# Attention queries turned by block transposes and DMAs; the recurrent heads' low parts made on GpSimd

## The chip, the cores and the metric

The kernel runs on one core of one Trainium2 chip. A core has five engines with a queue of instructions each, worked off in program order: TensorE (PE: matrix products and transposes, from SBUF into the banks of PSUM), VectorE (DVE), ScalarE (ACT), GpSimd (POOL, which reads and writes SBUF alone) and SyncE (SP, here the queue that issues nearly all DMAs). They meet through semaphores. The metric is the device time of one execution in microseconds: 992.14 us, the median of 3 runs (991.68 to 992.31). The granted TensorE clock is 1.000 over the whole span of the profiled execution.

## The reference

One residual block of a streaming encoder on x of shape (1, 1024, 1024), float32:

```python
h = rms_norm(x, g_mix)
aq, ak, av, mq, mk, mv, mo, mi, mf = split(h @ w_in)
aq = rms_norm(aq per head of 64, q_gain)      # 8 query heads
ak = rms_norm(ak per head of 64, k_gain)      # 2 key heads, 4 query heads share one
att = sliding window attention, chunks of 64, window 128: softmax(aq.ak/8 - slope*dist, with a sink) @ av
mh = sigmoid(mo) * mLSTM(mq, mk, mv, gates)   # 4 recurrent heads, chunkwise, causal convolution on mq, mk
x = x + concat(rms_norm(att, g_att), rms_norm(mh, g_ml)) @ w_out
x = x + (silu(h2 @ w_gate) * (h2 @ w_up)) @ w_down,   h2 = rms_norm(x, g_ffn)
```

## The kernel before

The 1024 tokens are T = 8 tiles of 128 (P); the model width is K = 8 slices of 128; N = 512. Every large product is made of three: each factor is split into a high part (rounded to the matrix format) and a low part (the difference), and TensorE adds high x high, high x low and low x high (`three`, L878 to L880). So each new factor costs a rounding copy (high) and a subtraction (low) on other engines.

All engines walk one list of units U. U = T to 4T-1: projections of keys, values, gates and of the recurrent heads. U = 4T to 5T-1 (s = U - 4T = 0 to 7): the query projection of tile s, 24 products, and beside it the attention of earlier tiles. U = 5T to 7T-1: two output units per tile (`out_unit`: attention heads first, recurrent heads second). Then the feed-forward part, which is more than two thirds of the time.

The change lies in U = 4T to 5T and somewhat beyond. In iteration s:

- TensorE: the query product of tile s (in its middle the transposes of the probabilities of tile s-4, L1040), then `att_transposes(s-1)` (L1010: the four 128x128 blocks of the scaled queries qn, into bank 2), `att_scores(s-2)` (L1027), `att_values(s-4)` (L1065, into bank 2) and a sum of squares (L1000). The query product of unit U waits for the scaled queries of two units earlier (`qn_ready`), since it reuses their bank; the two halves of the first output unit wait for the last two.
- ScalarE: copies the probabilities' first half (L1536), then the turned queries out of bank 2 (L1544, with the query gain), squares the query product (L1470), makes the high part of the recurrent heads' outputs (L1554), query scales, high parts of the attention output (L1567, L1568), and the eight exponentials of tile s-2 (L1582).
- VectorE, in this order: the copy of the probabilities' second half (L1846), sums and reciprocal of tile s-3 (L1851, L1852), its scaling of the second half (L1855), sums of the query squares (L1836), the biased scores of tile s-2 (L2086), their maxima (L2096), two operations on 128x8 values (L2097, L2099), the query scale (L2104) and the scaled queries qn of tile s (L2107), the low part of the recurrent outputs of tile s-1 (L2116) and of the attention output of tile s-4 (L2124).
- GpSimd, in a loop over the weight slices n = 4K+s: it scales the first half of the probabilities of tile s-3 as soon as the reciprocal is there (L762), splits a slice of w_out (L735, L737, L739), and adds squares of the attention output (L768, L771).
- SyncE, in its own loop over n: weight slices, each waiting for the split two before it; stores and loads of the recurrent outputs, which are turned from token rows to feature rows through memory (`store_mh`, `load_mh`: VectorE turns each 32x32 block in place, L2042, and the four stores put the blocks where they belong); the two parts of the position bias, x for the residual (x1), and the row of feed-forward gains.

Names: `qn` scaled queries by token, `qT` by feature, `prob`/`pT` probabilities and their transposes, `dsum` their sums, `nmx` maxima, `actT_hi`/`actT_lo` high and low parts of what w_out is multiplied with, `mh` recurrent outputs, `kT` keys by feature, `mixb_ready`/`mixa_ready` the semaphores that tell that a tile's low parts are there.

## Time and profile before

| | |
|---|---|
| median of 3 runs | 992.14 us |
| profiled execution | 992.37 us, its span 990.6 us |
| TensorE busy | 983.1 us, 4816 products and transposes |
| VectorE busy | 652.9 us |
| GpSimd busy | 667.2 us |
| ScalarE busy | 422.9 us |
| mean DMA rate | 78 GB/s |

The span runs from the first to the last instruction; the execution's time has 1.8 us more around it. Busy is the sum over an engine's operations. An engine's row with a waiting time names in brackets the idle time before it and what ended it. An operation that is held up after its start shows as a longer duration, not as idle time.

### The profile page before, as it was taken

The page shows a single profiled execution, that of the slowest core. Times are in us where ns is not written, and L with a number is a line of the kernel's source. Part 1 is how long each engine was busy: PE and PEld are TensorE (multiplying, and loading weights), DVE is VectorE, ACT ScalarE, POOL GpSimd, SP SyncE. Part 2 cuts the span into 40 slices and gives each one's busy share as a digit, 9 for nine tenths or more (in the row PEclk, how much of TensorE's full clock was granted, in tenths as well). Part 3 has the DMA queues.
Part 4 walks back from the last instruction along what each step waited for, and adds up shares of the span by engine and source line. Part 5 has one row for each costly group of instructions (what it writes and reads, how often), then busy time and mean ns, then how long its engine had stood idle before and what let it go on. Part 6 is the DMA issues. An engine that isn't in the chain of part 4 may idle for free.

```text
span 990.6 us, 13176 instructions
## 1 busy us (share of the span) xinstructions
PE 983.1 (99%) x4816; PEld 814.8 (82%) x4816; DVE 652.9 (66%) x808; ACT 422.9 (43%) x868; POOL 667.2 (67%) x529
## 2 busy tenths in 40 slices
PE   9999999999999999999999999999999999999998
PEld 7898888878888888888888888888888888888887
DVE  5596345569843696958757485866748577674485
ACT  5542155467622665525243342524334352433440
POOL 0164466626784328978868777877877787887792
PEclk9999999999999999999999999999999999999999
DMA  8634435541321002121121121122112112112213
GB/s 294 211 85 81 110 79 138 138 164 33 108 65 32 22 22 85 54 64 43 43 86 44 43 73 55 43 60 68 43 43 85 43 43 80 48 42 62 78 58 134
DMA packets 103592, 76.87 MB, mean 78 GB/s; under 512 B 30696, under 2 KB 83944, under 8 KB 103528
## 3 DMA queue, kind: packets, MB, share of 16 engines
q1 hardware_dynamic: 102168, 75.00, 25.2%
q10 hardware_dynamic: 1360, 1.02, 0.4%
q8 instruction: 39, 0.64, 0.3%
q14 instruction: 25, 0.20, 0.1%
HBM read 68.15 MB, written 7.36 MB: 76 GB/s over the span
## 4 chain that ended last, share of the span: by engine, by line
PE 90%; DVE 3%; DMA 2%; ACT 1%; SPq 1%; issue 1%; POOL 0%; ACTq 0%; DVEq 0%
PE banks L878 29%; PE banks L880 28%; PE banks L879 28%; DMA x_in<-in_x 1%; PE banks L1065 1%; PE banks L891 1%; PE banks L968 1%; ACT prob L1582 1%; PE banks L1040 1%; PE banks L980 0%; DMA rstd_b<-rstd_rows 0%; PE banks L1027 0%; DMA rstd_rows<-rpadT 0%; PE banks L990 0%; PE banks L953 0%
## 5 line engine op out<-in xcount | busy, mean ns | idle before, releaser
L808 POOL TENSOR_TENSOR wr_lo<-wr_raw,wr_hi 128x512 fp32r<-128x512 f32 x231 | 319.0, 1412 | 27.1 <-ACT wr_hi L1394 21.9
L802 POOL TENSOR_TENSOR wr_raw<-wr_raw,wr_raw 128x512 f32<-128x512 f32 x132 | 193.6, 1471 | 132.3 <-PE banks L880 72.7
L878 PE MATMUL banks<-hf_hi,wr_hi 128*128 128x512 f32 x616 | 240.2, 390 | 0.0
L879 PE MATMUL banks<-hf_lo,wr_hi 128*128 128x512 f32 x616 | 239.8, 389 | 0.0
L880 PE MATMUL banks<-hf_hi,wr_lo 128*128 128x512 f32 x616 | 239.8, 389 | 0.0
L1394 ACT ACTIVATE wr_hi<-wr_raw 128x512 fp32r<-128x512 f32 x231 | 136.6, 625 | 165.0 <-POOL wr_raw L802 106.0
L2246 DVE TENSOR_TENSOR x<-banks,x 128x1024 f32<-128x1024 f32 x138 | 168.8, 1225 | 51.5 <-PE banks L880 35.2
L878 PE MATMUL banks<-w_hi,actT_hi 128*128 128x512 f32 (+1 forms) x384 | 147.1, 383 | 0.9 <-POOL w_lo L739 0.8
L880 PE MATMUL banks<-w_hi,actT_lo 128*128 128x512 f32 (+1 forms) x384 | 143.3, 373 | 0.0
L879 PE MATMUL banks<-w_lo,actT_hi 128*128 128x512 f32 (+1 forms) x384 | 143.0, 372 | 0.0
L878 PEld LDWEIGHTS banks<-hf_hi,wr_hi 128*128 128x128 f32 x616 | 115.7, 188 | 24.4 <-issue 0.4
L880 PEld LDWEIGHTS banks<-hf_hi,wr_lo 128*128 128x128 f32 x616 | 115.7, 188 | 24.0
L879 PEld LDWEIGHTS banks<-hf_lo,wr_hi 128*128 128x128 f32 x616 | 115.7, 188 | 23.8
L878 PE MATMUL banks<-wr_hi,af_hi 128*128 128x512 f32 x308 | 120.0, 390 | 0.2 <-DVE x L2246 0.2
L879 PE MATMUL banks<-wr_lo,af_hi 128*128 128x512 f32 x308 | 119.9, 389 | 0.0
L880 PE MATMUL banks<-wr_hi,af_lo 128*128 128x512 f32 x300 | 116.8, 389 | 0.0
L2140 DVE TENSOR_TENSOR af_raw<-banks,af_raw 128x512 f32<-128x512 f32 x33 | 22.8, 691 | 128.9 <-PE banks L880 128.9
L739 POOL TENSOR_TENSOR w_lo<-w_raw,w_hi 128x512 fp32r<-128x512 f32 (+1 forms) x48 | 62.0, 1298 | 56.0 <-ACT w_hi L1410 53.4
L2164 DVE TENSOR_TENSOR af_lo<-af_raw,af_hi 128x512 fp32r<-128x512 f32 x75 | 88.8, 1226 | 0.3
L878 PEld LDWEIGHTS banks<-w_hi,actT_hi 128*128 128x128 f32 x384 | 72.2, 188 | 14.8 <-issue 1.4
L880 PEld LDWEIGHTS banks<-w_hi,actT_lo 128*128 128x128 f32 x384 | 72.2, 188 | 12.9
L879 PEld LDWEIGHTS banks<-w_lo,actT_hi 128*128 128x128 f32 x384 | 72.3, 188 | 11.4
(206 smaller groups left out, 1201.5 us busy)
## 6 DMA issues: line engine op xcount, KB each, us to landing
wr_raw<-in_w_up SPq DMA_DIRECT2D x46, 256.0 KB, 3.2
wr_raw<-in_w_gate SPq DMA_DIRECT2D x44, 256.0 KB, 3.4
wr_raw<-in_w_down SPq DMA_DIRECT2D x44, 256.0 KB, 3.1
w_raw<-in_w_in SPq DMA_DIRECT2D x32, 256.0 KB, 3.6
x_in<-in_x SPq DMA_DIRECT2D x4, 1024.0 KB, 13.1
w_raw<-in_w_out SPq DMA_DIRECT2D x16, 256.0 KB, 2.7
x<-in_x SPq DMA_DIRECT2D x8, 512.0 KB, 6.1
out<-x SPq DMA_DIRECT2D x16, 256.0 KB, 2.1
```

The source lines that it names most:

```text
L739: nc.gpsimd.tensor_tensor(w_lo[:, ring, 0:width], w, w_hi[:, ring, 0:width].bitcast(F32), ALU.subtract).then_inc(w_ready, 1)
L802: nc.gpsimd.tensor_tensor(wr_raw[slot(q, f)][:, :], wr_raw[slot(q, a)][:, :], wr_raw[slot(q, b)][:, :], ALU.subtract).then_inc(wsum, 1)
L808: nc.gpsimd.tensor_tensor(wr_lo[s][:, :], wr_raw[s][:, :], wr_hi[s][:, :].bitcast(F32), ALU.subtract).then_inc(wf_lo, 1)
L878: nc.tensor.matmul(ps, x_hi, wh, start=first, stop=False, skip_group_check=more)
L879: nc.tensor.matmul(ps, x_hi, wl, start=False, stop=False, skip_group_check=more)
L880: return nc.tensor.matmul(ps, x_lo, wh, start=False, stop=last, skip_group_check=more)
L891: last = nc.tensor.transpose(bank[2 + b][:, j * P:(j + 1) * P], h2buf[t % 2][:, (4 * b + j) * P:(4 * b + j + 1) * P], ident[:, :])
L968: last = nc.tensor.matmul(bank[6 + i][:, value_region(pair)], scd[:, 2 * pair + i, :], mvx[:, t, 2 * pair + i, :], start=pair == 0, stop=t ...
L1394: nc.scalar.activation(wr_hi[s][:, :], wr_raw[s][:, :], ACT.Copy).then_inc(wf_hi, 1)
L2140: V_.tensor_tensor(dst[:, :], src[:, :], dst[:, :], ALU.add).then_inc(added, 1)
L2164: V_.tensor_tensor(af_lo[b][f][:, :], af_raw[b][f][:, :], af_hi[b][f][:, :].bitcast(F32), ALU.subtract).then_inc(act_lo_s, 1)
L2246: V_.tensor_tensor(xs, banks[first + h][:, :, :], xs, ALU.add).then_inc(down_add, 1)
```

## The change

The transposes of the queries leave TensorE. VectorE turns the 32x32 blocks of qn into a new tile `qturn`, SyncE stores them to memory in four DMAs and loads them as `qT` in two. The query gain, which ScalarE's copy applied, is folded into the keys' scaling. The blocks of qT come in another order, so the scores index them differently. The bias loads move up by one slice in SyncE's queue. The low part of the recurrent outputs moves from VectorE to GpSimd (`head_low`).

```diff
@@ SyncE
+            def store_queries(t):
+
+                sp.wait_ge(block_turned, 2 + t + 1)
+                blocks = q_dram[t:t + 1, :, :].rearrange("a (c j) (g n) -> g j (a c) n", j=32, n=32)
+                for g in range(4):
+                    sp.dma_start(blocks[g],
+                                 qturn[32 * g:32 * g + 32, :].rearrange("j (c n) -> j c n", n=32)).then_inc(block_stored, 16)
+
+            def load_queries(t):
+
+                sp.wait_ge(block_stored, 16 * (8 + 4 * (t + 1)))
+                if t >= 2:
+                    sp.wait_ge(s_kv1, t - 1)
+                for c in range(2):
+                    sp.dma_start(qT[t % 2][:, 2 * c:2 * c + 2, :].rearrange("p b (i n) -> p (b i) n", i=2),
+                                 q_dram[t:t + 1, :, c * CHUNK:(c + 1) * CHUNK].rearrange(
+                                     "a (k p) n -> p (a k) n", p=P)).then_inc(block_back[t % 2], 16)
...
+                if n == 4 * K + 3:
+
+                    sp.wait_ge(mh_ready, T)
+                    sp.wait_ge(num_done, T)
+                    for i, c in enumerate((C_FIRST, C_BIAS)):
+                        sp.dma_start(bias[:, i, :], consts[:, c:c + N]).then_inc(late_s, 16)
+                if 0 <= n - 4 * K - 3 < T:
+                    store_queries(n - 4 * K - 3)
+                    load_queries(n - 4 * K - 3)
...
                 if n == 4 * K + 4:
-
-                    sp.wait_ge(mh_ready, T)
-                    sp.wait_ge(num_done, T)
-                    for i, c in enumerate((C_FIRST, C_BIAS)):
-                        sp.dma_start(bias[:, i, :], consts[:, c:c + N]).then_inc(late_s, 16)
@@ GpSimd
+            def head_low(t):
+
+                pool.wait_ge(mh_back, 16 * (t + 1))
+                pool.wait_ge(mixb_hi, t + 1)
+                a = slice(t % 4 * P, (t % 4 + 1) * P)
+                nc.gpsimd.tensor_tensor(actT_lo[:, t // 4, 4:8, a],
+                                        mh[:, t, :].rearrange("p (k n) -> p k n", k=4),
+                                        actT_hi[:, t // 4, 4:8, a].bitcast(F32),
+                                        ALU.subtract).then_inc(mixb_ready, 1)
...
+                if 0 <= n - 4 * K - 1 < T:
+                    head_low(n - 4 * K - 1)
                 if 0 <= n - 4 * K - 4 < T:
                     add_squares(n - 4 * K - 4)
@@ TensorE
-            def att_transposes(t):
-                pe.wait_ge(qn_ready, t + 1)
...
             def att_scores(t):
 
-                pe.wait_ge(qT_ready, t + 1)
+                pe.wait_ge(block_back[t % 2], 16 * ((4, 3)[t % 2] + 2 * (t // 2 + 1)))
...
-                            last = nc.tensor.matmul(bank[4 + kv][:, o:o + P], q[rows, 2 * b + c2, :],
+                            last = nc.tensor.matmul(bank[4 + kv][:, o:o + P], q[rows, 2 * c2 + b, :],
...
-                pe.wait_ge(qT_ready, min(t + 4, T))
...
-                if 0 <= s - 1 < T:
-                    att_transposes(s - 1)
@@ ScalarE
-                if 0 <= s - 1 < T:
-                    tt = s - 1
-
-                    act.wait_ge(q_tp, tt + 1)
-                    if tt >= 2:
-                        act.wait_ge(s_kv1, tt - 1)
-                    nc.scalar.activation(qT[tt % 2][:, :, :], bank[2][:, :].rearrange("p (k n) -> p k n", k=4),
-                                         ACT.Copy, scale=cols[:, G_Q:G_Q + 1]).then_inc(qT_ready, 1)
@@ VectorE
                         step(V_.tensor_scalar(kT[:, CHUNK + b * N:CHUNK + (b + 1) * N], bank[2 + b][:, :],
-                                              cols[:, G_K:G_K + 1], None, ALU.mult))
+                                              cols[:, G_K:G_K + 1], cols[:, G_Q:G_Q + 1], ALU.mult, ALU.mult))
...
                     if s >= 1:
-                        dve.wait_ge(q_tp, s)
+                        dve.wait_ge(block_turned, 2 + s)
...
-                if 0 <= s - 1 < T:
-                    tt = s - 1
-                    dve.wait_ge(mixb_hi, tt + 1)
-                    dve.wait_ge(mh_back, 16 * (tt + 1))
-                    a = slice(tt % 4 * P, (tt % 4 + 1) * P)
-                    V_.tensor_tensor(actT_lo[:, tt // 4, 4:8, a],
-                                     mh[:, tt, :].rearrange("p (k n) -> p k n", k=4),
-                                     actT_hi[:, tt // 4, 4:8, a].bitcast(F32),
-                                     ALU.subtract).then_inc(mixb_ready, 1)
+                    dve.wait_ge(qn_ready, s + 1)
+                    dve.wait_ge(block_stored, 16 * (8 + 4 * s))
+                    V_.transpose(qturn[:, :],
+                                 qn[:, :, :, :].rearrange("p i g d -> p (i g d)")).then_inc(block_turned, 1)
```

VectorE's queue in iteration s = 5, from the maxima of tile 3's scores to the low part of tile 1's attention output; before:

```order
L2096 TENSOR_REDUCE nmx<-prob_138 128x8 [waits scores_evac]
L2097 TENSOR_TENSOR nmx<-nmx,nsink 128x8 [waits dve_step]
L2099 TENSOR_TENSOR esk<-sink_b,nmx 128x8 [waits scores_max]
L2104 TENSOR_SCALAR qscale<-qrs,rstd 128x8 [waits q_transposed,q_rs]
L2107 TENSOR_TENSOR qn<-banks,qscale 128x2x4x64 [waits query_scales]
L2116 TENSOR_TENSOR actT_lo<-mh,actT_hi 128x4x128 [waits mh_loaded_by_feature,mixb_hi]
L2124 TENSOR_TENSOR actT_lo<-banks,actT_hi 128x4x128 [waits mixa_hi]
```

and now:

```order
L2108 TENSOR_REDUCE nmx<-prob_138 128x8 [waits scores_evac]
L2109 TENSOR_TENSOR nmx<-nmx,nsink 128x8 [waits dve_step]
L2111 TENSOR_TENSOR esk<-sink_b,nmx 128x8 [waits scores_max]
L2116 TENSOR_SCALAR qscale<-qrs,rstd 128x8 [waits key_and_query_blocks_turned,q_rs]
L2119 TENSOR_TENSOR qn<-banks,qscale 128x2x4x64 [waits query_scales]
L2125 STREAM_TRANSPOSE qturn<-qn 128x512 [waits key_and_query_blocks_stored,qn_ready]
L2131 TENSOR_TENSOR actT_lo<-banks,actT_hi 128x4x128 [waits mixa_hi]
```

The subtraction L2116 has gone from its place behind the scaled queries, and the block transpose L2125, which waits for them, stands there.

GpSimd's queue for weight slice n = 4K+5 (tile 2's probabilities, tile 4's recurrent outputs, tile 1's squares); before:

```order
L762 TENSOR_TENSOR prob_137<-prob_137,dsum 128x512 [waits p_inverse_sum]
L735 TENSOR_TENSOR w_hi<-w_raw,cols 128x512 [waits raw_loaded1]
L737 TENSOR_TENSOR w_raw<-w_raw,cols 128x512 [waits w_hi_done]
L739 TENSOR_TENSOR w_lo<-w_raw,w_hi 128x512 [waits w_gained]
L768 TENSOR_TENSOR sqb<-sqb 128x256 [waits sqa_done]
L771 TENSOR_TENSOR sqb<-sqb 128x128 [waits sqa_half]
```

and now:

```order
L784 TENSOR_TENSOR prob_137<-prob_137,dsum 128x512 [waits p_inverse_sum]
L757 TENSOR_TENSOR w_hi<-w_raw,cols 128x512 [waits raw_loaded1]
L759 TENSOR_TENSOR w_raw<-w_raw,cols 128x512 [waits w_hi_done]
L761 TENSOR_TENSOR w_lo<-w_raw,w_hi 128x512 [waits w_gained]
L792 TENSOR_TENSOR actT_lo<-mh,actT_hi 128x4x128 [waits mixb_hi,mh_loaded_by_feature]
L800 TENSOR_TENSOR sqb<-sqb 128x256 [waits sqa_done]
L803 TENSOR_TENSOR sqb<-sqb 128x128 [waits sqa_half]
```

The subtraction L792 stands between the slice's low part and the squares.

SyncE's queue from the last store of the recurrent outputs; before:

```order
L605 DMA mh_by_feature<-mturn 32x16x32 x3
L656 DMA w_raw<-in_w_out 128x512 [waits w_ready]
L614 DMA mh<-mh_by_feature 128x4x128 [waits mh_loaded_by_feature,ssb_done,mh_blocks_stored]
L656 DMA w_raw<-in_w_out 128x512 [waits w_ready]
L669 DMA bias<-consts 128x512 [waits num_done,mh_ready]
L669 DMA bias<-consts 128x512
L673 DMA x_116<-in_x 128x1024 [waits ssb_done]
```

and now:

```order
L605 DMA mh_by_feature<-mturn_111 32x16x32 x3
L665 DMA bias_134<-consts 128x512 [waits num_done,mh_ready]
L665 DMA bias_134<-consts 128x512
L639 DMA queries_by_feature<-qturn_144 32x16x32 [waits key_and_query_blocks_turned]
L639 DMA queries_by_feature<-qturn_144 32x16x32 x3
L648 DMA qT0_135<-queries_by_feature 128x4x64 [waits key_and_query_blocks_stored]
L648 DMA qT0_135<-queries_by_feature 128x4x64
L683 DMA w_raw_54<-in_w_out 128x512 [waits w_ready]
L614 DMA mh_115<-mh_by_feature 128x4x128 [waits mh_loaded_by_feature,ssb_done,mh_blocks_stored]
L639 DMA queries_by_feature<-qturn_144 32x16x32 [waits key_and_query_blocks_turned]
```

The bias stands ahead of the first weight slice, and each further weight slice stands behind one tile's stores and loads.

## Rows read from the trace of the kernel before

**Rows 1.** The page, busy time and share of each engine.

```profile
PE 983.1 (99%) x4816; PEld 814.8 (82%) x4816; DVE 652.9 (66%) x808; ACT 422.9 (43%) x868; POOL 667.2 (67%) x529
```

**Rows 2.** Waits of TensorE, 215 to 330 us: total, times, longest (us).

```profile
PE banks L1065 <- ACT qT L1544: 1.6, 1, 1.6
```

**Rows 3.** Timeline of TensorE: start us, us, engine, line, operation, out<-in, count.

```profile
238.40 0.60 PE L1010 MATMUL banks<-ident,qn 128*128 128x128 f32 x4
238.93 1.16 PE L1027 MATMUL banks<-kT,qT 64*128 64x128 f32 x16
...
247.76 0.60 PE L1010 MATMUL banks<-ident,qn 128*128 128x128 f32 x4
```

**Rows 4.** Timeline of VectorE over one round; in brackets idle time before.

```profile
229.46 0.20 DVE L1852 RECIPROCAL dsum<-dsum 128x8 f32<-128x8 f32 x1
...
230.97 0.69 DVE L1836 TENSOR_REDUCE qss<-pq 128x8 f32<-128x512 f32 x1 [0.59 <-ACT pq L1470]
...
234.15 0.65 DVE L2097 TENSOR_TENSOR nmx<-nmx,nsink 128x8 f32<-128x8 f32 x1
234.83 0.65 DVE L2099 TENSOR_TENSOR esk<-sink_b,nmx 128x8 f32<-128x8 f32 x1
235.41 0.22 DVE L2104 TENSOR_SCALAR qscale<-qrs,rstd 128x8 f32<-128x8 f32 x1
235.66 0.69 DVE L2107 TENSOR_TENSOR qn<-banks,qscale 128x512 f32<-128x512 f32 x1
236.27 0.68 DVE L2116 TENSOR_TENSOR actT_lo<-mh,actT_hi 128x512 fp32r<-128x512 f32 x1
236.87 0.68 DVE L2124 TENSOR_TENSOR actT_lo<-banks,actT_hi 128x512 fp32r<-128x512 f32 x1
...
238.36 0.20 DVE L1852 RECIPROCAL dsum<-dsum 128x8 f32<-128x8 f32 x1
```

**Rows 5.** Timeline of GpSimd over the same round.

```profile
229.74 1.54 POOL L762 TENSOR_TENSOR prob<-prob,dsum 128x512 f32<-128x512 f32 x1 [2.64 <-DVE dsum L1852]
...
233.48 1.29 POOL L739 TENSOR_TENSOR w_lo<-w_raw,w_hi 128x512 fp32r<-128x512 f32 x1
234.73 0.73 POOL L768 TENSOR_TENSOR sqb<-sqb 128x256 f32<-128x256 f32 x1
...
238.65 1.55 POOL L762 TENSOR_TENSOR prob<-prob,dsum 128x512 f32<-128x512 f32 x1 [2.64 <-DVE dsum L1852]
```

**Rows 6.** VectorE's 128x512 block transposes: count, ns min/median/max, first and last start.

```profile
L2042 DVE STREAM_TRANSPOSE mturn<-mh x8: 696/711/712, 138.4 to 193.4; 128x512 f32<-128x512 f32 x8
```

**Rows 7.** Timeline of SyncE's DMA issues around 196 us.

```profile
194.13 1.95 SPq L605 DMA_DIRECT2D mh_by_feature<-mturn  x4
...
197.61 0.38 SPq L614 DMA_DIRECT2D mh<-mh_by_feature  x1
...
198.64 1.82 SPq L669 DMA_DIRECT2D bias<-consts  x2
```

**Rows 8.** Tile mh_by_feature, stores and loads: from issue to landing.

```profile
DMA to landing us min/median/max: 1.7/2.5/4.1
```

**Rows 9.** Timeline of VectorE: first tile's queries, scores and reciprocal; scaled queries of tiles 3, 7.

```profile
196.04 0.69 DVE L2107 TENSOR_TENSOR qn<-banks,qscale 128x512 f32<-128x512 f32 x1
...
205.37 1.28 DVE L2086 TENSOR_TENSOR prob<-banks,bias 128x512 f32<-128x512 f32 x2
...
211.66 0.20 DVE L1852 RECIPROCAL dsum<-dsum 128x8 f32<-128x8 f32 x1
...
217.39 0.69 DVE L2107 TENSOR_TENSOR qn<-banks,qscale 128x512 f32<-128x512 f32 x1
...
253.91 0.69 DVE L2107 TENSOR_TENSOR qn<-banks,qscale 128x512 f32<-128x512 f32 x1
```

**Rows 10.** Timeline of TensorE: first scores; the product behind the last scaled queries.

```profile
203.36 1.16 PE L1027 MATMUL banks<-kT,qT 64*128 64x128 f32 x16
...
254.65 0.50 PE L878 MATMUL banks<-w_hi,actT_hi 128*128 128x512 f32 x1
```

More of the change, by code:

```diff
@@ L241, in hymba_block @@
         pT1, e = place("pT1", [P, 8, P], at=e)
+        qturn, e = place("qturn", [P, N], at=e)
         qT, prob, pT = [qT0, qT1], [prob0, prob1], [pT0, pT1]
@@ L342, in hymba_block @@
         sc_done = sem("sc_done")
-        key_turned = sem("key_blocks_turned")
-        key_stored = sem("key_blocks_stored")
-        key_back = [sem(f"keys_loaded_by_token{i}") for i in range(2)]
+        block_turned = sem("key_and_query_blocks_turned")
+        block_stored = sem("key_and_query_blocks_stored")
+        block_back = [sem(f"keys_by_token_then_queries_by_feature_loaded{i}") for i in range(2)]
         d_exp = sem("d_exp")
@@ L362, in hymba_block @@
         qn_ready = sem("qn_ready")
-        q_tp = sem("q_transposed")
         mh_turned = sem("mh_blocks_turned")
@@ L366, in hymba_block @@
         mh_back = sem("mh_loaded_by_feature")
-        qT_ready = sem("qT_ready")
         mixb_hi = sem("mixb_hi")
@@ L551, in hymba_block @@
         key_dram = nc.dram_tensor("keys_by_token", [S, 2 * P], F32, kind="Internal").ap()
+        q_dram = nc.dram_tensor("queries_by_feature", [T, N, P], F32, kind="Internal").ap()
         nm_dram = nc.dram_tensor("nm_rows", [T, MH * P], F32, kind="Internal").ap()
@@ L617, in store_keys @@
             def store_keys(p):
-                sp.wait_ge(key_turned, p + 1)
+                sp.wait_ge(block_turned, p + 1)
                 blocks = key_dram.rearrange("(c j) (p g i) -> p g j c i", j=32, p=2, i=32)
@@ L622, in store_keys @@
                     sp.dma_start(blocks[p, g],
-                                 kturn[p][32 * g:32 * g + 32, :].rearrange("q (c i) -> q c i", i=32)).then_inc(key_stored, 16)
+                                 kturn[p][32 * g:32 * g + 32, :].rearrange("q (c i) -> q c i", i=32)).then_inc(block_stored, 16)
             def load_keys(t):
                 if t == 0:
-                    sp.wait_ge(key_stored, 16 * 8)
+                    sp.wait_ge(block_stored, 16 * 8)
                 if t >= 2:
@@ L631, in load_keys @@
                 sp.dma_start(kw[t % 2][:, :, :].rearrange("p h d -> p (h d)"),
-                             key_dram[t * P:(t + 1) * P, :]).then_inc(key_back[t % 2], 16)
+                             key_dram[t * P:(t + 1) * P, :]).then_inc(block_back[t % 2], 16)
+            def store_queries(t):
[12 more added lines that the diff above has]
+                                     "a (k p) n -> p (a k) n", p=P)).then_inc(block_back[t % 2], 16)
             for n in range(K, NS):
@@ L1001, in att_sumsq @@
                                  stop=True).then_inc(ssa_mm, 1)
-            def att_transposes(t):
-                pe.wait_ge(qn_ready, t + 1)
-                if t >= 4:
-                    pe.wait_ge(mixa_ready, t - 3)
-                blocks = bank[2][:, :].rearrange("p (b c i n) -> p b c i n", b=2, c=2, i=2)
-                for i in range(4):
-                    last = nc.tensor.transpose(blocks[:, i // 2, :, i % 2, :],
-                                               qn[:, i, :, :].rearrange("p a b -> p (a b)"), ident[:, :])
-                last.then_inc(q_tp, 1)
             def att_scores(t):
-                pe.wait_ge(qT_ready, t + 1)
+                pe.wait_ge(block_back[t % 2], 16 * ((4, 3)[t % 2] + 2 * (t // 2 + 1)))
                 if t >= 1:
@@ L1937, in _ @@
                         dve.wait_ge(qk_ready, 3 + p)
-                        V_.transpose(kturn[p][:, :], qkT[:, 2 + p, :]).then_inc(key_turned, 1)
+                        V_.transpose(kturn[p][:, :], qkT[:, 2 + p, :]).then_inc(block_turned, 1)
                 if U == 2 * T + 3:
@@ L1978, in _ @@
                     V_.tensor_tensor(enm[:, :], bank[6][:, 0:32], bg[:, 0:32], ALU.subtract).then_inc(enm_arg_ready, 1)
-                    dve.wait_ge(key_stored, 16 * 8)
+                    dve.wait_ge(block_stored, 16 * 8)
                     step(V_.memset(cst[:, :, :], 0.0))
@@ L2023, in _ @@
                     if s < T - 1:
-                        dve.wait_ge(key_back[s % 2], 16 * (s // 2 + 1))
+                        dve.wait_ge(block_back[s % 2], 16 * (s // 2 + 1))
                         V_.tensor_tensor(kw[s % 2][:, :, :], kw[s % 2][:, :, :],
```

## The prediction

> **What bounds the kernel now.** I read the page first: TensorE is busy 983.1 of 990.6 us [rows 1]. So a microsecond off TensorE's queue is a microsecond off the total, and one in which it waits is one more, unless a wait takes back what was saved. The list of waits of the stretch in which the change lies (215 to 330 us) comes next: TensorE waits there once, 1.6 us, for the queries that ScalarE copies out of a bank [rows 2]. Then the timelines of that stretch, one engine at a time. On TensorE a tile's four query transposes start at 238.40, the scores at 238.93, the next tile's transposes at 247.76 [rows 3]: a round is 9.36 us, of which the transposes hold 0.53.
>
> VectorE's round is read from reciprocal to reciprocal (L1852): 229.46 to 238.36, 8.90 us [rows 4]. VectorE is thus only 0.46 us per tile faster than TensorE, less than the 0.53 that TensorE is to lose. And its round holds waits that are not for semaphores: L2097, 128x8 values, takes 0.65 us and ends at 234.80, 0.03 after GpSimd's L739 ended (233.48 + 1.29); L2099, as small, takes 0.65 and ends 0.02 after L768 (234.73 + 0.73) [rows 4, 5]. These operations read two small tiles in SBUF and stand still while a GpSimd operation runs; between two GpSimd operations that follow each other directly, one of them gets through. L2107 and L2124, with an operand in PSUM, run their 0.6 to 0.7 regardless.
>
> The Trainium skill ("SBUF — State Buffer", section "SBUF: two separate sides") says that the pair of ports which VectorE and GpSimd share is locked for a whole instruction by the one that starts first, and that an operation of VectorE with two SBUF inputs takes part. The two L rows agree to 0.03 us. If the pair were shared by bandwidth instead, a new operation on GpSimd would hold up VectorE hardly at all, and the result would be that of the third case below; by the rule it is the forecast.
>
> **The change part by part.** Times are those of the profiled execution (992.37 us); the median of the runs is 992.14, so what I add, I add to the median.
>
> *TensorE, removed.* Eight groups of four transposes, 0.53 each by the start of what follows [rows 3]: 4.24 us at most. The wait of 1.6 [rows 2] goes as well, but the attention values then wait for ScalarE's copy of the probabilities, which stands right ahead of the query copy in the same queue. How much of the 1.6 that leaves no row tells: 0 to 1.6, I take half, 0.8, and need it for a rival only.
>
> *ScalarE, removed.* Eight query copies. ScalarE is the releaser of no other long wait of TensorE; nothing directly.
>
> *VectorE.* Per tile a subtraction goes that took 0.60 (L2116 to L2124, 236.27 to 236.87 [rows 4]). A 128x512 block transpose comes, 0.71 by the eight of the same shape [rows 6], and it waits for the end of the scaled queries ahead of it (0.69 and a hand-over of 0.06, where the next operation used to start after 0.61). From the scaling L2107 to the reciprocal the round had 235.66 to 238.56, 2.90; now 2.90 + 0.14 + 0.11 = 3.15.
>
> *GpSimd.* One 128x512 subtraction per tile, between L739 and L768. The nearest row is L739, the same form: 1.29, or 1.25 from start to start when the next follows directly (233.48 to 234.73 [rows 5]). GpSimd has room (it idles 2.64 us before its next round [rows 5]), so it costs nothing there. It costs on VectorE. Call R the end of the reciprocal (229.66). GpSimd starts its round then, because it waits for just that result: L739 runs from R + 3.82 to R + 5.11, the new subtraction to R + 6.36, L768 to R + 7.05. VectorE reaches L2097 at R + 3.82 to 3.90 if it has no idle time (230.97 to 234.15 is 3.18; ahead of 230.97 stand 0.59 of idle time, and back-to-back starts overlap by 0.08). That is a tie with the start of L739 to within 0.1 us. If L2097 gets in ahead, L2099 stands until R + 5.11 and L2104 until R + 6.36, and with 0.06 for the hand-over the scaling starts at R + 6.42. Then the round is 6.42 + 3.15 = **9.57 us**. If L739 gets in ahead, each of the three is caught one operation later, L2104 behind L768, and the scaling starts at R + 7.11 and the round is **10.26**. Both are more than TensorE's new 9.36 - 0.53 = 8.83, so VectorE becomes the bound, and TensorE waits for its results.
>
> *DMA path of the first tile.* SyncE's queue has the two bias loads (1.82) moved ahead of the query stores. The last store of the recurrent outputs is issued from 194.13 for 1.95, so the stores of tile 0 start at 196.08 + 1.82 = 197.90 [rows 7]. The turned tile is ready by then (196.04 + 0.69 + 0.06 + 0.71 = 197.50 [rows 9]). From the first of four stores to past the wait for their landing it took 3.48 (194.13 to 197.61 [rows 7]): 201.4, and 0.2 for the bias bytes ahead of them. Two loads at 0.4 each, then a landing. For loads of 256-byte pieces there is no row; stores in 128-byte pieces and loads in 512-byte pieces of this layout took 1.7 to 4.1, median 2.5 [rows 8]. I take the median, as pieces of both sizes are in it: 201.6 + 0.8 + 2.5 = 204.9, bounds 204.1 and 206.5. TensorE reaches the scores of tile 0 at 203.36 - 2 x 0.53 = 202.3 [rows 10], so it waits 2.6 us, and with 1.16 for the scores and two hand-overs the biased scores start at 206.2 instead of 205.37 [rows 9, 10].
>
> The Trainium skill ("DMA: Bandwidth & Descriptors", section "Specifications") sets 512 B as the least piece for full rate. By it the 256-byte loads land at the pace of the slower rows, about 1 us later, and the sum would end 1 us higher; the median above leans on rows that hold both sizes.
>
> *The sum.* R of tile 0 was 211.86 (L1852 at 211.66 [rows 9]); it comes 0.85 later: 212.7. The scaling of tile 3 is at R + 6.42 = 219.1 (before 217.39). To R of tile 1: 3.15 without L2124's 0.60, which that round lacks: 221.7. Three rounds of 9.57 give R of tile 4 at 250.4, and the scaling of tile 7 at 256.8, where it was at 253.91: 2.9 late. TensorE waits for just that one in the middle of its first output unit; the row after it starts 0.74 behind it (254.65 [rows 9, 10]). So the whole queue behind is 2.9 later, less 0.5 for the last transposes, plus about 0.3 for the rounds with output units in which GpSimd still has one new subtraction (bounds 0 and 0.7): **+2.7 us**. Behind that TensorE has no idle time that could take the delay up: 983.1 busy leaves 7.5 in all, 1.6 of it the wait above. Result: 992.14 + 2.7 = **994.8 us**, own range 993.7 to 996.8 (landing -0.8 or +1.6, last term -0.3 or +0.4).
>
> Other edits: the second factor on the key scaling has its operand in a column already there, same 128x512 pass; the later query round trips (0.75 + 0.71 + 3.5 + 0.8 + 2.5 = 8.3 us from the scaling to the scores) lie beside two rounds; the loads of x and g_row, which follow the second tile's in SyncE's queue, delay the third tile's by what they take to land. Up to 4.5 us of that are covered (the third rival below works it out), and an excess would cost once.
>
> **Rivals.**
> - *Every small operation caught* (round 10.26). For: the tie; nothing in the rows decides it. The first round has no L768 behind the new subtraction, so it loses 0.2, the three after it 0.69 each, and the last scaling 0.69: 3.0 us more, 997.8. Own range 996.7 to 999.8.
> - *VectorE isn't held longer* and TensorE stays the bound. Price: -4.24 - 0.8 + 2.6 = -2.4, so 989.7; -5.0 (987.1) if the first queries come back before 202.3. Own range 987 to 992. For it: VectorE had 0.59 of idle time in its round, and the blocked time is only some 0.9 of 8.90 (0.65 twice, less 0.2 each for work as small as L2104's). Against: the order on GpSimd is fixed and starts with R, so the new 1.25 us fall on L2099 or L2104 every time.
> - *The round trip decides.* VectorE wants the scores of a tile 2 x 9.57 - 6.42 + 1.26 = 14.0 us after its scaling; less 1.2 for the scores, 12.8. So it decides from a trip of 12.8 us on, against 8.3 worked out. For: SyncE's queue also holds weight loads that wait for GpSimd (L739 two weight slices earlier, which ends before the tile's scaling). At 15 us it is 1.1 per round, five rounds: 1000.
>
> **How the numbers follow.** Forecast 0.38, every operation caught 0.30, VectorE not held 0.25, round trip 0.07. About 0.2%, 2 us, is what a measurement of this kernel can tell from no change: below 990.2 is faster, above 994.1 slower. Of the third case 0.17 lies below 990.2 and 0.08 above; of the forecast 0.09 lies below 994.1. So faster 0.17, same 0.17, slower 0.66. The range 989.0 to 999.2 leaves out the lower part of the third case (0.09), the top of the second (0.05) and most of the round trip (0.05).
>
> **What would show it.** The distance of VectorE's reciprocals between tiles 1 and 4: 9.5 to 9.6 (forecast), 10.2 to 10.4, or 8.9 and less. L2099's and L2104's successors (they move by twelve lines) at 1.2 us each, ending with GpSimd's two subtractions. TensorE's waits: some 2.6 us ahead of the first scores, some 2 to 3 ahead of the second half of the first output unit. The landing of the query loads at 2.5 us. The forecast is wrong if the small operations keep their 0.65 us, if TensorE's rounds fall to 8.8, or if the first queries are back by 202.

## The result, and the profile after

The changed kernel takes 1000.81 us (median of 4 runs, 1000.31 to 1001.37) against 992.01 (991.68 to 992.31) for the kernel before on the same chip: a ratio of 1.0088, 95% interval 1.0076 to 1.0100. It is slower by 0.9%, as predicted, but that is 8.8 us instead of 2.7: the forecast of 994.8 is 6.0 too low, and the result lies outside the range. The profiled execution took 1001.37 us, its span 999.5.

The page's busy times, the answer to [rows 1]:

```profile
PE 984.1 (98%) x4784; PEld 814.4 (81%) x4784; DVE 659.0 (66%) x808; ACT 418.3 (42%) x860; POOL 677.6 (68%) x537
```

The 32 transposes are gone (4816 to 4784), yet TensorE is busy 1.0 us longer. The list of its waits, 185 to 310 us (total, times, longest), where [rows 2] had one of 1.6, says the first half of why:

```profile
PE banks L1050 <- DMA qT<-queries_by_feature: 8.3, 2, 4.8
PE banks L912 <- DVE qn L2119: 2.1, 1, 2.1
```

TensorE waits twice for queries on their way through memory (ahead of the scores of the first and the third tile) and once for the last scaled queries. The windows say the second half. Columns: stretch and length, busy time of PE, PEld, DVE, ACT, POOL with instructions, TensorE's granted clock as a share of full speed, DMA share, GB/s. The stretch of the change as a whole, first before, then after:

```profile
186.00:300.00 114.00, 112.24 (x730) 92.25 (x729) 78.78 (x147) 61.30 (x220) 71.09 (x70) 1.00 0.29 93
```

```profile
186.00:300.00 114.00, 103.68 (x656) 83.95 (x655) 80.82 (x143) 55.94 (x208) 72.30 (x70) 0.96 0.46 121
```

and after, the places at which the clock is not full:

```profile
206.00:208.00 2.00, 2.00 (x11) 1.54 (x8) 1.23 (x2) 0.00 (x0) 0.00 (x0) 0.50 1.02 201
208.00:210.00 2.00, 2.00 (x8) 1.56 (x7) 1.86 (x6) 0.45 (x3) 0.00 (x0) 0.69 0.07 11
226.00:228.00 2.00, 1.94 (x18) 1.71 (x20) 0.00 (x0) 0.00 (x0) 1.84 (x3) 0.57 0.72 120
...
264.00:266.00 2.00, 2.00 (x6) 1.54 (x5) 1.93 (x5) 0.00 (x0) 0.55 (x1) 0.50 0.73 126
```

Idle time in the stretch grew from 114 - 112.24 = 1.76 to 114 - 103.68 = 10.32 us, 8.6 more. Behind each of the three waits the clock stands at 0.50, the 1.2 GHz level, for a while; TensorE counts as busy there, but its 128x512 products start 0.43 us apart instead of 0.23. Busy time times (1 - clock), summed over the eight windows under 1.00, is 5.0 us. So 8.6 + 5.0 - 4.24 for the transposes = 9.4, less 0.7 of idle time that the stretch ahead of 186 us has less: 8.7 of the span's 8.9.

What VectorE does in a late round, the answer to [rows 4]. In brackets, here as below, idle time and what ended it:

```profile
245.09 0.20 DVE L1864 RECIPROCAL dsum<-dsum 128x8 f32<-128x8 f32 x1
...
249.25 1.17 DVE L2109 TENSOR_TENSOR nmx<-nmx,nsink 128x8 f32<-128x8 f32 x1
250.46 1.21 DVE L2111 TENSOR_TENSOR esk<-sink_b,nmx 128x8 f32<-128x8 f32 x1
251.59 0.78 DVE L2116 TENSOR_SCALAR qscale<-qrs,rstd 128x8 f32<-128x8 f32 x1
252.40 0.69 DVE L2119 TENSOR_TENSOR qn<-banks,qscale 128x512 f32<-128x512 f32 x1
...
255.12 0.20 DVE L1864 RECIPROCAL dsum<-dsum 128x8 f32<-128x8 f32 x1
...
261.73 0.69 DVE L2119 TENSOR_TENSOR qn<-banks,qscale 128x512 f32<-128x512 f32 x1
```

and GpSimd beside it, the answer to [rows 5]:

```profile
249.11 1.29 POOL L761 TENSOR_TENSOR w_lo<-w_raw,w_hi 128x512 fp32r<-128x512 f32 x1
250.36 1.28 POOL L792 TENSOR_TENSOR actT_lo<-mh,actT_hi 128x512 fp32r<-128x512 f32 x1
251.60 0.74 POOL L800 TENSOR_TENSOR sqb<-sqb 128x256 f32<-128x256 f32 x1
```

L2109 starts 0.14 after L761 and ends 0.02 after it (250.42 to 250.40); L2111 ends 0.03 after L792, L2116 0.03 after L800. In this round all three are caught, as in the second case of the prediction; the scaled queries start at 252.40, 7.11 after the reciprocal's end. No other round has all three caught. Reciprocals start at 213.08, 223.78, 234.91, 245.09 and 255.12: rounds of 10.70, 11.13, 10.18 and 10.03.

The first two are longer for another reason, which SyncE's issues show:

```profile
209.26 0.93 SPq L648 DMA_DIRECT2D qT<-queries_by_feature  x2
210.23 0.50 SPq L683 DMA_DIRECT2D w_raw<-in_w_out  x1
210.78 2.13 SPq L695 DMA_DIRECT2D x<-in_x  x4
212.96 0.58 SPq L696 DMA_DIRECT2D g_row<-in_g_ffn  x1
213.57 4.82 SPq L639 DMA_DIRECT2D queries_by_feature<-qturn  x4
222.31 0.93 SPq L648 DMA_DIRECT2D qT<-queries_by_feature  x2
```

The loads of x and g_row (five of 128x1024 f32, 2.6 MB) stand right ahead of the third tile's query stores. The turned tile is ready at 211.34 (L2125 at 210.63 for 0.71), but SyncE is still issuing these loads and starts the stores 2.2 later. From the first store to past the wait for their landing it took 213.57 to 222.31, 8.74 us, where [rows 7] had 3.48. Two engines wait for that:

```profile
222.39 0.71 DVE L2125 STREAM_TRANSPOSE qturn<-qn 128x512 f32<-128x512 f32 x1 [1.86 <-DMA queries_by_feature<-qturn]
226.06 1.90 PE L1050 MATMUL banks<-kT,qT 64*128 64x128 f32 x16 [4.85 <-DMA qT<-queries_by_feature]
```

VectorE's next block transpose can't overwrite `qturn` before the store has landed, and TensorE waits 4.85 us. The third tile's trip, scaling to scores, is 209.90 to 226.06: 16.2 us, over the 12.8 that the prediction gave as the point from which the trip decides.

The Trainium skill ("DMA: Bandwidth & Descriptors", section "Queues, rings and completion order") says that each DMA engine consumes descriptors in the order of its ring. The store behind 2.6 MB of loads agrees: 8.74 us instead of 3.48, though this row alone can't tell order in the ring from a shared rate.

### The profile page after: what moved, and what is told of

Read it like the earlier page. It is cut to its first block, busy times and chain, and to the rows that moved or that the text cites. A ratio compares the mean times of both kernels' runs of the same rounds, so it can differ in the third digit from the quotient of the medians.

```text
span 999.5 us, 13157 instructions
## 1 busy us (share of the span) xinstructions
PE 984.1 (98%) x4784; PEld 814.4 (81%) x4784; DVE 659.0 (66%) x808; ACT 418.3 (42%) x860; POOL 677.6 (68%) x537
## 4 chain that ended last, share of the span: by engine, by line
PE 92%; DVE 3%; DMA 2%; SPq 2%; issue 1%; ACT 0%; DVEq 0%
PE banks L912 28%; PE banks L914 28%; PE banks L913 28%; PE banks L967 2%; PE banks L971 1%; PE banks L976 1%; DMA queries_by_feature<-qturn 1%; SPq L639 1%; PE banks L925 1%; PE banks L1002 1%; PE banks L1087 1%; PE banks L1050 1%; PE banks L1014 0%; PE banks L1063 0%; PE banks L1024 0%
## 5 line engine op out<-in xcount | busy, mean ns | idle before, releaser
L761 POOL TENSOR_TENSOR w_lo<-w_raw,w_hi 128x512 fp32r<-128x512 f32 (+1 forms) x48 | 62.5, 1308 | 55.4 <-ACT w_hi L1430 52.9
```

What stands on the lines that cost most here:

```text
L761: nc.gpsimd.tensor_tensor(w_lo[:, ring, 0:width], w, w_hi[:, ring, 0:width].bitcast(F32), ALU.subtract).then_inc(w_ready, 1)
```

## The experiments

Times are medians; each ratio is to runs of the kernel before on the same chip (its medians there 991.94 to 992.19). A difference between two experiments is one of medians; where the intervals of the two ratios overlap, the text says so.

**The loads of x and g_row, taken apart.**

```diff
-                    for t in range(4):
-                        sp.dma_start(x1[:, t, :], x_t[t]).then_inc(x1_s[0], 16)
+                if 0 <= n - 4 * K - 4 < 4:
+                    t = n - 4 * K - 4
+                    sp.dma_start(x1[:, t, :], x_t[t]).then_inc(x1_s[0], 16)
+                if n == 4 * K + 8:
                     sp.dma_start(g_row[:, :], g_ffn[0:1, :].to_broadcast([P, D])).then_inc(gf_s, 16)
```

> The changed kernel, but SyncE issues the four x loads one per weight slice, each behind a tile's query loads, and the g_row load after them, instead of all five behind the second tile's. Theory (VectorE's chain sets the end, and the loads lengthen it): the third tile's store no longer takes 8.7 us to its landing but some 3.5 to 5; TensorE's wait of 4.85 ahead of the third tile's scores goes or falls below 1.5, with its fall of the granted clock; VectorE's first two rounds, 10.70 and 11.13, come to about 10.0, so the last scaled queries are 1.8 earlier, and the time falls by 1.8 to about 999.0, not by the whole wait. Rival (each wait of TensorE counts by itself): 4.85 and its slow stretch go, about 994.5. Rival (the loads were not the cause of the late store): no change, 1000.8.

996.45 us (995.13 to 997.47), ratio 1.0043 (1.0028 to 1.0058): 4.4 less, more than the theory's 1.8 and less than the rival's 6.3. The four executions fall in two pairs: 995.13 and 995.64 with a mean granted clock of 0.998, 997.26 and 997.47 with 0.997 and 0.995; the rows here are of the one of 995.13. The third tile's store now took 211.92 to 216.63, 4.7 us; the wait of 4.85 is gone. VectorE's rounds are 8.75, 9.35, 9.35, 9.35. That they fell below 10.0 is what I had not expected; VectorE and GpSimd in one of them:

```profile
245.09 0.17 DVE L2111 TENSOR_TENSOR nmx<-nmx,nsink 128x8 f32<-128x8 f32 x1
245.29 1.13 DVE L2113 TENSOR_TENSOR esk<-sink_b,nmx 128x8 f32<-128x8 f32 x1
246.35 1.33 DVE L2118 TENSOR_SCALAR qscale<-qrs,rstd 128x8 f32<-128x8 f32 x1
247.71 0.69 DVE L2121 TENSOR_TENSOR qn<-banks,qscale 128x512 f32<-128x512 f32 x1
```

```profile
245.11 1.30 POOL L763 TENSOR_TENSOR w_lo<-w_raw,w_hi 128x512 fp32r<-128x512 f32 x1
```

The first small operation (L2111 here) now starts 0.02 ahead of GpSimd's L763 and takes 0.17. The scaling comes 247.71 - 241.28 = 6.43 after the reciprocal's end: the forecast's case, to 0.01. In the round shown of the changed kernel the tie was lost because VectorE had to wait for the query squares: the row L1848 starts at 246.08, 0.03 after ScalarE has made them and 0.99 after the reciprocal's start; in the experiment it is 0.85. In the round ahead of it, which begins with the reciprocal at 234.91, the same wait is long enough to be seen as idle time:

```profile
237.17 0.69 DVE L1848 TENSOR_REDUCE qss<-pq 128x8 f32<-128x512 f32 x1 [1.33 <-ACT pq L1490]
```

ScalarE squares the query product as soon as TensorE has it, and TensorE was late by then. So the late DMA cost twice: in its own two rounds (10.70 + 11.13 against 8.75 + 9.35, 3.7), and in the two rounds behind, one with this wait of 1.33 and one with the lost tie (0.8 + 0.7).

**The clock: products in the waits.**

```diff
             def att_scores(t):
+                if t == 0:
+                    keep_warm(3, 4, 3)
+                    keep_warm(1, 2, 3)
+                if t == 2:
+                    keep_warm(5, 4, 3)
+                    keep_warm(1, 1, 3)
...
+                    if j == 0 and part == 1:
+                        keep_warm(2, 4, 3)
...
```

> The changed kernel, with products of ones added on TensorE into a bank that is free there, just ahead of its three waits (about 3.0, 4.5 and 1.7 us of them, a little less than each wait). They compute nothing that is used. Theory (the granted clock falls because TensorE stands still): the granted clock stays at 1.00 from 200 to 270 us, the scores of the first and third tile take 1.16 instead of 1.52 and 1.90, the 1.6 behind the last wait go, and the time falls by 1.6 (last wait alone) to 2.7 (the scores too, which VectorE waits for): 998.1 to 999.2. Rival (the clock falls for another reason, or costs nothing): 1000.8 or, by products that overrun the waits, up to 0.6 more.

The arguments are a count, a width in 128 columns and the bank, which is free there. 998.67 us (998.53 to 999.76), as the theory has it: 2.1 less, with no window under 1.00, and the first scores in 1.16. The intervals of the ratios just overlap (1.0054 to 1.0084 here), the executions don't. Of the 5.0 us of lost work only these 2.1 came back. On top of the first experiment, without those of the third tile, whose wait is gone there:

> The kernel with the x loads one per weight slice (996.45 us), and products of ones on TensorE in its first and third wait (3.0 and 1.7 us of them; they compute nothing that is used). Theory (what is left between that kernel and the forecast of 994.8 is the fall of the granted clock): the clock stays at 1.00, the first scores take 1.16, and the time is 994.3 to 995.3. Rival (the fall costs nothing, since VectorE is the bound): 996.0 to 996.9.

995.29 us (994.76 to 995.37), ratio 1.0030 (1.0018 to 1.0041): 1.2 less than without the products, no window under 1.00; the intervals overlap, and the 1.2 is not clear of the first experiment's spread. With the loads apart and the clock held, the kernel is within 0.5 us of the forecast, and its last scaling at 257.26 (forecast 256.8). Part of that is luck: R of the first tile came at 214.03 instead of 212.7, 1.3 late, and each of the four rounds behind it was 0.2 shorter than forecast.

**Each half of the change alone.** First the query path alone, the subtraction back on VectorE behind the block transpose:

> The changed kernel, with the low part of the recurrent outputs back on VectorE, behind the block transpose: the query path alone is changed. Theory (GpSimd's new subtraction holds the small operations): the scaling comes 6.0 after the reciprocal as before instead of 7.1, then 2.90 + 0.71 + 0.14 to the next, so rounds of 9.75 instead of 10.0 where no DMA is late, the last scaling 0.3 to 1.2 earlier, and 999.6 to 1000.5. Rival (the round trip of the queries sets the rounds, not VectorE's own queue): 10.0 as they are, the same time. Rival (the subtraction on GpSimd holds nobody): rounds longer by the 0.6 that VectorE takes back, five of them, 1003.8.

999.36 us (997.83 to 999.79), ratio 1.0069 (1.0052 to 1.0086): just under the theory's 999.6 and not apart from the changed kernel by the intervals. The late third store is still there (waits of 3.57 and 3.04 for queries). What the rows do show is the hold: the scaling comes 6.02 after the reciprocal's end (245.54 to 251.56), as in the kernel before (238.56 to 244.58). Then the subtraction alone, in the kernel before:

> The kernel before, with the low part of the recurrent outputs on GpSimd, at the place that the change gives it: the other half of the change alone. TensorE still turns the queries. Theory (the new subtraction holds VectorE's small operations): the scaling comes 6.4 or 7.1 after the reciprocal instead of 6.0, and 2.3 instead of 2.9 lie behind it, so VectorE's round is 8.75 to 9.45 and TensorE's 9.36 stays the bound: 992.0, up to 993 with the last scaling. VectorE is to show small operations of 1.1 to 1.3 us. Rival (this half is what costs): rounds of 10, 995 or more. Rival (nobody is held): 0.5 to 1 faster, since VectorE's last round is shorter by 0.6.

998.66 us (998.41 to 998.71), ratio 1.0066 (1.0051 to 1.0081). My theory was wrong by 6 us, and so was the rival's reason: the rounds are 9.3. GpSimd, SyncE and VectorE show it:

```profile
198.73 1.29 POOL L770 TENSOR_TENSOR actT_lo<-mh,actT_hi 128x512 fp32r<-128x512 f32 x1 [9.36 <-ACT actT_hi L1566]
```

```profile
203.51 0.34 SPq L656 DMA_DIRECT2D w_raw<-in_w_out  x1
203.95 0.86 SPq L669 DMA_DIRECT2D bias<-consts  x2
```

```profile
209.53 1.29 DVE L2098 TENSOR_TENSOR prob<-banks,bias 128x512 f32<-128x512 f32 x2 [4.80 <-DMA bias<-consts]
```

The new subtraction waits for ScalarE's high part, the split of the next weight slice stands behind it on GpSimd, a weight load in SyncE's queue waits for that split (issued at 203.51; 198.03 before), and the bias loads stand behind the weight load. If so, the change's other edit, the bias ahead of that weight load, is what covers it:

> The kernel before with the subtraction on GpSimd, as tried alone (998.66 us, where VectorE waited 4.80 us for the bias, whose loads stood in SyncE's queue behind a weight slice that waited for GpSimd), and the bias loads one slice earlier, as the change has them. Theory (the 6.7 us were the late bias, with TensorE's wait of 3.94 and its slow stretch): they go, VectorE's rounds are about 9.3, under TensorE's 9.36, and the time is 992.0 to 993.5. Rival (the subtraction's hold on VectorE is the larger part): 995 or more.

993.91 us (993.30 to 994.55), ratio 1.0018 (1.0009 to 1.0027): 4.75 of the 6.7 were the late bias. Left are 1.7 us for the subtraction itself, 0.4 over the theory: the last scaling is at 255.44 instead of 253.91, by the held operations: rounds of 9.30 instead of 8.90, and the last scaling 7.10 after the reciprocal's end instead of 6.44.

**Another place for the subtraction.** It stands ahead of the scaling of the probabilities, alone, then with the loads apart, then also with the bias between the first tile's stores and loads:

```diff
+                if 0 <= n - 4 * K - 2 < T:
+                    head_low(n - 4 * K - 2)
                 if 0 <= n - 4 * K - 3 < T:
                     normalise(n - 4 * K - 3)
...
-                if 0 <= n - 4 * K - 1 < T:
-                    head_low(n - 4 * K - 1)
```

> The changed kernel, with GpSimd's new subtraction moved from behind the slice's low part to the start of the next round, ahead of the scaling of the probabilities, where GpSimd waits 1 to 2.6 us for VectorE's reciprocal anyway. Theory (it costs by its place, beside VectorE's small operations): the scaled queries come about 6.0 instead of 7.1 after the reciprocal, rounds about 9.1 to 9.3 instead of 10.0 from the fourth tile on, the last scaling 2.5 to 4 earlier, the third wait of TensorE falls below 1 us, and the time is 996.0 to 998.5. Rival (held by the subtraction wherever it stands, or the rounds are set by DMAs): 1000.8 within 0.5.

998.97 us (997.75 to 999.97): 1.8 less, short of what the theory wanted; the intervals of the ratios overlap (1.0054 to 1.0084 here), the executions don't. The first two rounds are still long (10.17 and 11.86, the loads); the two behind them are 9.59 and 8.93, and TensorE's third wait is gone.

> The changed kernel with two edits tried one at a time before: the x loads one per weight slice, and GpSimd's new subtraction ahead of the scaling of the probabilities. Theory (two causes that add: the late third store and the held operations): VectorE's rounds 8.9 to 9.2, the last scaling 1.5 earlier than with the x loads alone, TensorE's third wait under 1 us and without its 1.3 of slow products, so 992.5 to 994.5. Rival (either edit already removes the same wait, they don't add): 996, as with the x loads alone. Rival (TensorE's bound shows through): 990 or less.

992.92 us (992.44 to 994.32), ratio 1.0012 (1.0003 to 1.0021): the two edits at least add (7.9 less, where 4.4 and 1.8 make 6.2). Rounds are 8.89, 8.91, 8.80, 8.80, and the clock stays at 1.00 over waits of 3.16 and 1.19.

> As the one before it, and the two bias loads issued between the first tile's query stores and loads instead of ahead of the stores. Theory (the first trip is long because the bias bytes, 512 KB, stand ahead of the stores in the DMA queues): the stores start 0.9 earlier and land some 1 to 2 us sooner, TensorE's wait ahead of the first scores falls from 3.7 to 1.5 to 2.7, and the time by 0.7 to 1.5 from the kernel without this edit. Rival (the bias bytes then delay the query loads by as much, or the bias itself is late for VectorE): no change within 0.5.

991.25 us (990.82 to 992.10), ratio 0.9992 (0.9982 to 1.0002): 1.7 less than without the last edit, and not to be told from the kernel before. But TensorE's first wait only fell from 3.16 to 2.85; the second tile's wait for its queries, 1.19 in the kernel without the edit, went.

**The tie by itself.** Tiny clears, once on GpSimd (`memset` of one value per partition, behind `normalise`), once on VectorE (behind its scaling):

> The changed kernel, with two tiny clears (one value per partition, about 0.1 us each, of a tile that nothing reads) added on GpSimd behind its scaling of the probabilities: more work, 0.2 us later. Theory (the rounds are 10.0 because L2109 comes 0.14 us after the start of L761, a tie lost): VectorE now gets L2109 in ahead, in 0.17 to 0.2 us instead of 1.17, the scaling comes 6.6 instead of 7.1 after the reciprocal, rounds of about 9.55 instead of 10.0 to 10.2 from the third tile on, so the last scaling is about 1 earlier and the time 999.3 to 1000.2. Rival (the rounds are set by DMAs or by GpSimd's sum of work): 1000.8, or up to 1 us slower.

1001.04 us (999.43 to 1003.63; the rows are of the execution of 1003.63): no gain. The clears moved GpSimd by only 0.07, VectorE again came late from the wait for the squares, and the tie was lost once more (L2113 at 251.36, L762 at 251.34).

> The kernel with the x loads one per weight slice (996.45 us; in its profile VectorE gets L2111 in 0.02 us ahead of GpSimd's L763 in every round, rounds of 9.35), with two tiny clears on VectorE (one value per partition, of a tile that nothing reads) behind its scaling of the probabilities: VectorE reaches the small operations 0.1 to 0.2 us later. Theory (who is first of the two decides, by hundredths): the tie is now lost in every round, the first small operation takes 1.2 instead of 0.17, the scaled queries come 7.1 instead of 6.4 after the reciprocal, rounds of 9.9 to 10.2 instead of 9.35, three of them and the last scaling: 2 to 3 us more, 998.0 to 999.5. Rival (the added work counts as itself): 0.2 per round, 997.4 at most.

996.15 us (994.16 to 997.78) against 996.45: no difference in the time. In two rounds the tie flips, where the theory had it in every round; VectorE, then GpSimd:

```profile
235.21 1.29 DVE L2114 TENSOR_TENSOR nmx<-nmx,nsink 128x8 f32<-128x8 f32 x1
```

```profile
235.21 1.28 POOL L764 TENSOR_TENSOR w_lo<-w_raw,w_hi 128x512 fp32r<-128x512 f32 x1
```

Both start at the same printed time here, and in another round, at 225.83, they do too and the operation takes 0.17: closer than 0.01 us the rows don't tell who is first. Two rounds become 10.02, but the round at 225.83 and the last scaling keep the tie, and the first scores ran at full clock in this profile (1.16 instead of 2.02), so R of the first tile is 0.73 earlier: the last scaling is only 0.8 later. The flip is shown, its price in the total is not.

**The hand-over at the last scaled queries.** The second half of the first output unit goes into a bank that is free, so it need not wait; in the changed kernel, and in the best one so far:

```diff
-                        pe.wait_ge(qn_ready, T - 1 + part)
+                        pe.wait_ge(qn_ready, T - 1)
...
+                    if (j, part) == (1, 1):
+                        pe.wait_ge(qn_ready, T)
+                    ps = bank[3 if (j, part) == (0, 1) else part][:, :]
...
```

> The changed kernel with that last edit alone: the second half of the first output unit in another bank. Theory (the sum of the prediction: what TensorE loses is handed over at the last scaled queries): the wait of 2.06 and the 1.6 of slow products behind it go, 997.2, up to 999 where VectorE is then late for the probabilities of the last tiles. Rival (the time is lost elsewhere, in the two waits for the queries): 1000.8, TensorE just waits a little later.

> The kernel with the x loads one per slice, the subtraction early and the bias behind the stores (991.25 us), and the second half of the first output unit put into a bank that is free then, so that it does not wait for the last scaled queries. Theory (that wait, 1.47 us, is all that this end of VectorE's chain costs): it goes, nothing else is late (the last queries have some 3 us to spare on their trip), and the time is 989.8 to 990.6, faster than the kernel before. Rival (VectorE's chain is late for what comes behind, too): the wait comes back at the probabilities of the last tiles, 991.0 to 991.5.

1001.19 us (1001.05 to 1001.41) and 991.84 (991.02 to 993.23): nothing gained in either. The wait for qn is gone from both lists, and another stands there. Of the first kernel, then of the second:

```profile
PE banks L1087 <- ACT pT L1559: 1.2, 2, 1.0
```

```profile
PE banks L1088 <- ACT pT L1560: 1.2, 2, 1.0
```

TensorE now waits for probabilities, which come out of the same chain. In the changed kernel the slow stretches also grew: 0.50 in each of the windows from 206 to 212 and from 226 to 232 us. How much of the missing gain is this and how much the new wait stays open there. In the second kernel no window is under 1.00, so there it is the new wait.

**One held operation less.** In the kernel of 991.25 us ScalarE makes the query scale:

```diff
+                    nc.scalar.activation(qscale[:, :], qrs[:, :], ACT.Copy,
+                                         scale=rstd[:, s:s + 1]).then_inc(q_scale, 1)
...
-                    V_.tensor_scalar(qscale[:, :], qrs[:, :], rstd[:, s:s + 1], None, ALU.mult).then_inc(q_scale, 1)
...
```

> The kernel with the x loads one per slice, the subtraction early and the bias behind the stores (991.25 us), and the query scale (128x8 values, 0.77 us in its rounds because a GpSimd operation holds it) made by ScalarE behind its inverse root instead of by VectorE. Theory (VectorE's chain is the bound of this stretch): the scaled queries come about 5.3 instead of 6.1 after the reciprocal, the wait of 1.47 ahead of the second half of the first output unit falls below 0.8, TensorE's waits fall by 0.7 to 1.5 in all, and the time is 989.8 to 990.6. Rival (TensorE's own round of 8.8 is the bound by now, and only the first trip is lost): 991.0 to 991.6.

990.82 us (988.86 to 991.83), ratio 0.9986 (0.9977 to 0.9995): between the theory's 990.6 and the rival's 991.0, and below both kernels, though by less than the 0.2% that one measurement can tell. Its whole stretch, and its only wait:

```profile
186.00:300.00 114.00, 111.71 (x707) 91.08 (x706) 78.70 (x139) 59.37 (x220) 82.17 (x78) 0.99 0.51 130
```

```profile
PE banks L1051 <- DMA qT<-queries_by_feature: 2.3, 1, 2.3
```

Idle time is 2.29 us, nearly that of the kernel before, all of it the first tile's trip; the scaled queries no longer hold TensorE.

## Why the prediction missed

Right, and to what size:

- *TensorE, removed.* Its rounds, where it does not wait, are 8.91 by the start of the scores (236.34 to 245.25), 8.83 forecast; the wait of 1.6 for ScalarE's copy went too.
- *DMA path of the first tile,* by two errors that cancel. The loads landed after a median of 2.6 over all tiles (2.5 taken). But the stores went out at 196.47 instead of 197.90, and from the first of them to past the wait took 5.62 (to 202.09), where the sum has 3.48 and 0.2 for the bias bytes ahead. With the bias loads behind the stores, in the kernel of 991.25 us, it was still 4.69, so these bytes are a part of it only. TensorE waited 3.42 instead of 2.6, the biased scores came at 206.77 instead of 206.2, R at 213.28 instead of 212.7.
- *Small operations held by GpSimd.* In the round shown every end is within 0.03 us of a GpSimd end. The two scaling times worked out, R + 6.42 and R + 7.11, both occur (6.43 with the loads apart, 7.11 in the round shown here); rounds with a wait in them have others.
- *VectorE's part behind the scaling* was sized at 3.15 and is 2.92 (252.40 to 255.32): the block transpose is 0.71 long, but the next operation starts 0.63 behind it. Rounds with the tie won are 9.35, not 9.57.

Wrong:

- *Other edits: "up to 4.5 us of that are covered ... an excess would cost once".* This is the step that failed, 4.4 of the 6.0 us (the first experiment). The prediction names the delay by the loads of x and g_row and gives it no size. The trip came to 16.2 instead of 8.3: 2.2 more ahead of the stores, 5.3 more until they had landed (8.74 for 3.48), 0.4 behind them. That is 7.9, with 4.5 covered. The excess cost in the rounds of two tiles, then in the two rounds behind by the late query squares. I had seen that the loads follow the second tile's in SyncE's queue, but took the landing from stores with nothing large ahead of them. A row of the kernel before, from its list of DMA issues (KB, us from issue to landing), would have sized it:

```profile
g_row<-in_g_ffn SPq DMA_DIRECT2D x1, 512.0 KB, 8.6
```

  This is the last of the same five loads. If the stores behind it land no sooner, they take 8.6 instead of 3.48: an estimate of 5.1 more, above the 4.5. The third case ("the round trip decides", 0.07) is what happened, for one tile, and it brought the second ("every small operation caught") with it in one round. I had priced the two as independent.
- *No term for the clock.* The sum counted each wait as its length. Behind each, in the changed kernel, came some 1.7 us of lost work (the 5.0 over three); holding the clock gave 2.1 in the changed kernel and 1.2, not clear of the spread, with the loads apart. With both mended the time is 995.29, 0.5 over the forecast.
- *GpSimd: "it costs nothing there".* The new subtraction's own wait was not followed down its queue. Alone it costs 6.7 us, 4.75 of them by way of the bias loads. The change has a bias edit that covers just these, to which the prediction gave a cost and no use.
- *The hand-over.* The sum let the loss end at one wait, for the last scaled queries. Taking that wait away gained nothing: in the kernel of 991.25 us, at full clock, TensorE then waited for the probabilities, another result of the same chain.

## What to carry to other kernels

When a transfer on the critical path shares a queue with bulk loads, add the bytes queued ahead of it to its landing time, for each tile and not for the first alone, and spread the bulk over the rounds. Where two engines tie to within a tenth of a microsecond, ask what could make either late: the outcome is not a chance of its own, it follows from the other delays. A wait that an operation brings to a new engine must be followed down that engine's queue and the queues that wait for it, and a wait of TensorE can cost more than its length if the clock falls behind it.

## What the runs showed of the hardware

TensorE's granted clock fell to 0.50 behind waits of 2.06, 3.42 and 4.85 us in the changed kernel, but stayed at 1.00 behind the wait of 1.6 before, and over 3.16 and 2.85 in two of the experiments; behind 2.23 it fell in one (the clears on GpSimd), behind 2.20 in another (those on VectorE) it did not. The length of the wait alone doesn't tell. Products that compute nothing, put into the waits, kept its mean at 1.000 in all four executions, where the four of the changed kernel have 0.995 to 0.997.

Which of VectorE and GpSimd starts first, by as little as 0.02 us, decides whether VectorE's operation is held: started at 245.09 against 245.11, a 128x8 operation took 0.17 (the first experiment); started at 251.36 against 251.34, it took 1.29 (the clears on GpSimd). The Trainium skill ("SBUF — State Buffer", section "Who interferes with whom") has the order of issue decide who blocks; both pairs agree. So do the profiles of all the kernels here: where the first small operation met GpSimd's last split of the weight slice, the 29 that started 0.01 to 0.09 ahead took 0.17 each, the 26 that started 0.02 to 0.19 behind took 1.12 to 1.29, and of six closer than 0.01 three were held.
